# Second MLP's down pairs: order of the block splits and of one bank-freeing addition

### What is the reference?

```python
# D_MODEL = 1024, SEQ = 1024, DEPTH = 2, D_FF = 4096, float32
for layer in range(DEPTH):
    ...                                   # token mixer or attention
    h = _modulate(_rmsnorm(x, norm_g[layer, 1]), sh2, sc2)
    y = jnp.square(jax.nn.relu(h @ mlp_w_up[layer])) @ mlp_w_down[layer]
    x = x + g2[:, None, :] * y
```

### Which lines change?

Three moves of instructions, none added or removed. On both ScalarE and VectorE the split of block N4 in a group's first pair goes directly behind the split of block M22: on ScalarE ahead of the copy of weight block WA, on VectorE ahead of the two additions that follow product M21, the low part of WA and the addition of N3's product. In the last pair VectorE makes one of the four HID_LO parts, then adds M22's bank into X, and then makes the other three; before, all four came first.

```diff
@@ ScalarE, down_pairs @@
                     if j == 0:
                         b_hi(M22, g)
+                        b_hi(N4, g)
                     d_hi(q + 1, WA)
                     if refill:
                         b_hi(M11, g + 1)
-                    if j == 0:
-                        b_hi(N4, g)
                     d_hi(q + 1, W3)
@@ VectorE, down_pairs @@
                     if j == 0:
                         b_lo(M22, cut + 5)
+                    if j == 0:
+                        b_lo(N4, cut + 6)
                     done(q, 3)
                     to_x(q, 1, bank(M21), 0, 0)
                     to_x(q, 4, D_PART[:], 0, 1)
@@
                     done(q, 4)
                     dve.tensor_tensor(D_KEPT[:], bank(N3), D_KEPT[:], ALU.add).then_inc(sem["d_add"], 1)
-                    if j == 0:
-                        b_lo(N4, cut + 6)
                     to_x(q, 7, D_KEPT[:], 1, 1)
                     to_x(q, 7, D_KEPT[:], 1, 0)
                     if last:
                         cut_lo(dve, Count(t0 + UPS + 5))
-                        for i in range(4):
-                            hid_lo(Count(1), i, 1, HRAW[1])
+                        hid_lo(Count(1), 0, 1, HRAW[1])
                     if refill:
                         b_lo(M11, cut + 7)
                     if not last:
                         d_lo(q + 1, W3)
                     done(q, 5)
                     to_x(q, 6, bank(M22), 0, 1)
+                    if last:
+                        for i in range(1, 4):
+                            hid_lo(Count(1), i, 1, HRAW[1])
                     if refill:
                         b_lo(N1, cut + 8)
```

### What does the profiler show before the change?

One profiled execution on the slowest core, in us unless ns is written; L12 is line 12 of the kernel. 1 busy time (PEld: TensorE's weight loads), 2 busy tenths in 40 slices (PEclk: granted clock), 3 DMA queues, 4 the chain that ended last, 5 costly groups with the idle time before them and its releaser, 6 DMA issues. The chain is left out here.

```text
span 2561.0 us, 33801 instructions
## 1 busy us (share of the span) xinstructions
PE 2484.8 (97%) x12076; PEld 2028.1 (79%) x12076; DVE 1712.5 (67%) x2132; ACT 1041.6 (41%) x1486; POOL 149.1 (6%) x155
## 2 busy tenths in 40 slices
PE   6999999999999999999999999999999999998998
PEld 4888888888888878888898887666788888877877
DVE  6878776668876666666633545777259777588873
ACT  5553342236445431111311335777326544434321
POOL 0000000000000000000000003666000000000000
PEclk9999999999999999999999999999999999999999
DMA  6335573213444475553142364554333444734412
GB/s 256 128 136 185 192 261 117 99 58 125 163 160 152 172 272 187 186 206 135 48 151 75 112 176 136 127 128 107 123 115 107 144 158 149 270 113 151 175 43 111
DMA packets 135898, 378.54 MB, mean 148 GB/s; under 512 B 12656, under 2 KB 29040, under 8 KB 131824
## 3 DMA queue, kind: packets, MB, share of 16 engines
q1 hardware_dynamic: 135792, 377.11, 43.2%
HBM read 279.54 MB, written 97.52 MB: 147 GB/s over the span
## 5 line engine op out<-in xcount | busy, mean ns | idle before, releaser
L2435 PE MATMUL PS<-H_HI,W_HI 128*128 128x512 f32 x700 | 277.1, 396 | 3.3 <-DVE H_LO L1643 2.2
L2437 PE MATMUL PS<-H_HI,W_LO 128*128 128x512 f32 x700 | 272.9, 390 | 0.0
L2436 PE MATMUL PS<-H_LO,W_HI 128*128 128x512 f32 x700 | 272.6, 389 | 0.0
L2435 PE MATMUL PS<-HID_HI,W_HI 128*128 128x512 f32 x640 | 251.3, 393 | 7.2 <-DVE HID_LO L1869 3.3
L411 ACT ACTIVATE W_HI<-RAW 128x1024 fp32r<-128x1024 f32 x90 | 93.9, 1057 | 386.4 <-PE PS L2437 292.0
L2437 PE MATMUL PS<-HID_HI,W_LO 128*128 128x512 f32 x640 | 249.7, 390 | 0.0
L2436 PE MATMUL PS<-HID_LO,W_HI 128*128 128x512 f32 x640 | 249.7, 390 | 0.0
L1699 DVE SCALAR_TENSOR_TENSOR X<-PS,MODV,X 128x1024 f32<-128x1024 f32 x76 | 97.4, 1282 | 145.6 <-PE PS L2437 138.3
L2356 DVE TENSOR_TENSOR_SCAN KEEP<-PS,MASK 128x1024 f32<-128x1024 f32 (+3 forms) x112 | 147.6, 1349 | 46.9 <-ACT PS L1520 37.6
L2435 PEld LDWEIGHTS PS<-H_HI,W_HI 128*128 128x128 f32 x700 | 131.5, 188 | 32.9 <-DVE H_LO L1643 4.2
L2437 PEld LDWEIGHTS PS<-H_HI,W_LO 128*128 128x128 f32 x700 | 131.4, 188 | 28.3
(11 more groups left out here) (270 smaller groups left out, 5811.7 us busy)
## 6 DMA issues: line engine op xcount, KB each, us to landing
RAW<-in_wt SPq DMA_DIRECT2D x184, 512.0 KB, 4.1
MODRAW<-in_modw SPq DMA_DIRECT2D x96, 512.0 KB, 3.3
B_RAW<-block_scratch SPq DMA_DIRECT2D x21, 1024.0 KB, 8.0
hid_scratch<-TN SPq DMA_DIRECT2D x66, 256.0 KB, 2.2
HRAW<-hid_scratch SPq DMA_DIRECT2D x8, 2048.0 KB, 8.6
hid_scratch<-SCR SPq DMA_DIRECT2D x60, 256.0 KB, 2.2
x_scratch<-X SPq DMA_DIRECT2D x3, 4096.0 KB, 13.4
X<-x_scratch SPq DMA_DIRECT2D x6, 2048.0 KB, 8.7
```

The source lines that it names most:

```text
L2435: pe.matmul(dst, w_hi, m_hi, start=first, stop=False)
L2436: pe.matmul(dst, w_hi, m_lo, start=False, stop=False)
L2437: return pe.matmul(dst, w_lo, m_hi, start=False, stop=last)
```

### What were the times without the change?

| | |
|---|---|
| median of 3 runs | 2564.92 us |
| the profiled execution: its own time | 2562.76 us |
| its span | 2561.0 us |
| PE busy | 2484.8 us (97%) |
| DVE busy | 1712.5 us (67%) |
| ACT busy | 1041.6 us (41%) |
| mean granted TensorE clock | 0.996 |
| down pairs, in the span | about 2257 to 2511 us |

### What did the forecast say?

TensorE sets the pace through the down pairs, but waits for VectorE's splits in each group's first pair. Gains 6.7 (N4 waits) + 2.2 (end) + 1.6 (clock) = 10.5 us; 2564.9 - 10.5 = 2554.4 us, likely 2551.3 to 2558.3.

### Faster or slower?

The edit hardly moved the run time (-0.47%).

| | before | after |
|---|---|---|
| median (6 runs each) | 2563.53 us | 2551.34 us |
| lowest to highest | 2561.92 to 2565.44 us | 2550.78 to 2552.59 us |
| profiled execution, its own time / span | 2562.76 / 2561.0 us | 2552.59 / 2550.9 us |
| PE busy | 2484.8 us | 2485.9 us |
| mean granted TensorE clock | 0.996 | 0.995 |

The ratio of after to before is 0.9953, 95% interval 0.994 to 0.9966: between 8.7 and 15.4 us of 2563.53 us. The same work is done (33801 instructions in both), and PE's busy time is 1.1 us longer while the span is 10.1 us shorter, so over the whole span what has gone is idle time.

A forecast was written before the change was run, and what follows sets the result against it.

The forecast's parts named there:

- The waits ahead of N4: Each group's first pair: three TensorE waits for N4's low part, 5.9 us, go; with restart delay of about 0.25 us each, 6.7 us.
- The slack of the low part of WA: Second group's first pair: WA's low part, pushed back to about 2362.1, still precedes its reader at about 2363.1 by some 1 us.
- The way to a slower kernel: WA's later low part stops the next pair's first product, half clock follows in three groups: about 2569 us; slower, chance 0.02.
- The end: Last pair: TensorE's 3.13 us idle before M22's addition goes, about 1 us is lost behind remaining HID_LO parts; net 2.2 us.
- The waits for N3's and M22's blocks: Second group's first pair: the earlier waits, for N3's block and M22's block, stay; no gain counted.
- the clock given back: Half clock after two removed waits, 1.3 and 1.7 us: about 1.6 of 3.0 us comes back, since shorter waits may shift it.

### Why was the prediction right in the waits, and too small in the clock?

The main cause of the gain is VectorE's order: with it alone changed, and ScalarE's as before, the kernel took 2551.55 us beside 2563.91 us. In each group's first pair VectorE made the low part of N4's block behind four small instructions whose results TensorE needed only later, and at the end it made four HID_LO parts ahead of the one addition that let TensorE go on. Directly behind M22's split, N4's low part is ready before M22's product is over, and the three waits (2.04, 2.50 and 1.40 us) are zero in the trace. The forecast was 2554.4 us in a range of 2551.3 to 2558.3 us; measured were 2551.34 us, at the range's lower edge, 12.2 us below before where 10.5 was forecast. Of the 3.1 us between forecast and measurement, 1.4 us is the starting point (the forecast counted from 2564.92 us, the median of 3 runs; that of 6 is 2563.53), and most of the rest is clock.

- **The waits ahead of N4, forecast at 6.7 us with their restart delay: held.** With this split alone moved the kernel took 2554.49 us beside 2563.91 us, and the trace gained 3.90, 2.78 and 1.29 us over the three groups. Pure wait is seen in the second group with VectorE's order changed and ScalarE's not: there as before no matmul ran at half clock, and the stretch gained 2.77 us, where 2.50 idle and 0.25 restart were forecast. (The restart is seen before the change: the matmul behind the 2.50 us wait starts 2.89 us after the one ahead of it and the next 0.31 us later, against 0.23 us each without a wait.) With N4's split pushed one place further back than in the kernel before, the three waits grew from 5.9 to 9.7 us in all and the kernel took 2571.2 us: the place of the split sets them. One reading beside it was wrong, without weight in the sum: the forecast, like the description of the kernel before, put four splits into each group's first pair, but in group one VectorE makes only two there (M22's from 2268.55 us, N4's from 2273.81); the other two are made before the pairs begin. So group one has the wait for N4's block and neither of the earlier two.
- **The slack of the low part of WA, forecast at about 1 us: held.** With N3's product at full clock (ScalarE's order as before) WA's low part ended at 2358.93 us and its reader began at 2359.93, 1.0 us later. In the trace of the change it is 2.1 us (2359.6 and 2361.72), because N3's product ran at half clock and put TensorE 1.1 us later. No new wait appeared in either. The way to a slower kernel began there and did not open.
- **ScalarE's copy was moved too, and did next to nothing.** With its old order the kernel took 2551.55 us; group one's first pair took 0.22 us more than in the changed kernel and the third group's stretch and the end were within 0.03 us; the second group's was 1.1 us shorter, by the clock of N3's product.
- **The end, forecast at 2.2 us net without the clock: held, with two small slips that nearly cancel.** The 3.13 us idle and its restart, together about 3.4 us, went. The HID_LO parts came 1.13 us apart where TensorE uses 0.68, three times, which cost 1.35 us; the forecast's own 1.15 and 0.68 us give 1.4, but it took about 1, and it left the restart out. The last stretch gained 3.63 us, of which 1.6 us is clock and 2.0 us wait. With the end changed alone it gained 3.65 us, and the kernel took 2559.8 us.
- **The waits for N3's and M22's blocks, forecast to stay: half held.** N3's, in groups two and three, are there as before (3.7 us each). M22's in the second group (1.14 us before) was gone in the trace after, since N3's product ran at half clock and VectorE caught up meanwhile; with N3 at full clock, as in the run with ScalarE's old order, it is there with 1.16 us.
- **The mis-sized term is the clock given back: 1.6 us forecast, 2.9 us in the traces.** By stretch (each group's first pair, and the end) it is what the gain leaves over the removed waits with their restart: 3.90 - 2.3 = 1.6 in group one, 1.65 - 2.75 = -1.1 in group two, 2.44 - 1.65 = 0.8 in group three, 3.63 - 2.05 = 1.6 at the end. The forecast had taken the full price of both half-clock stretches that follow a removed wait, 1.3 and 1.7 us, and then discounted it for clock that would move elsewhere. Both came back in full: in six traces of six, half clock stood in group one's first pair where the wait for N4's block was (three traces) and not where it was gone, and so at the end with the 3.13 us wait. Half clock that was new in the second group, in N3's product, cost 1.1 us, not the 2.4 us that twelve slow matmuls take, because TensorE would have waited for M22's block behind it anyway (83.52 us, against 82.40 us with ScalarE's order as before and N3's product at full clock); and the third group's got shorter by itself. What can be laid to the change is the 3.2 us behind the removed waits. The other two, -1.1 and +0.8 us, are the chance of two executions: among the three traces with N4's split moved on VectorE, the second group's stretch differs by 1.1 us and the third's by 1.15 us. So it is in part luck that almost nothing was lost elsewhere, where the forecast had allowed 1.4 us for it.

The half-clock records start 0.43 us apart, full-clock ones 0.23 us. The Trainium skill, "TensorE: Matmul & The Clock Gate", section "Wait — 56ns, not 53.3ns?", gives 426.7 ns at 1.2 GHz and 215.7 ns at 2.4 GHz for 512 columns. The first agrees with this trace; the second is lower than the 227 ns that these matmuls take. At 227 ns the twelve matmuls of a product take 2.72 us, and that is what a split has to hide behind.

### What carries over to other kernels?

Where two engines are in balance only over several stages, look at the helper's queue at the place where the leading engine waits: list what stands ahead of the awaited instruction, find the reader of each, and move the awaited one ahead of all that has a later reader, counting the slack of what is pushed back (here 1 to 2 us for the low part of WA). Price an idle gap of TensorE, such as the 2.0 and 3.1 us ones here, as the gap and the half clock that follows it in the trace; but price half clock that falls inside a stretch where TensorE waits for the helper anyway only by what exceeds that wait. And compare traces between marks around the changed code, since the part ahead of it differed by 5.75 us between executions.

### What did the runs show of the hardware?

- Which waits of TensorE are followed by half clock (1.2 of 2.4 GHz) is not settled by their length. Behind waits of 0.15 to 1.40 us it never was, behind the 3.13 us at the end always (three traces of three: before, with N4's split alone moved, and with it pushed back). Behind the same wait of 3.66 us ahead of N3, in six traces and two groups each, it ran for 0 to about 14 matmuls: none in the second group before and with ScalarE's old order, 12 and 14 in the third group before and with the end changed alone. Behind 2.50 us there was none, behind 2.04 us it was there in both traces that had that wait, and behind the 2.70, 3.50 and 3.51 us of the kernel with N4's split pushed back it was there too. The Trainium skill, "TensorE: Matmul & The Clock Gate", section "What's actually happening", says of a kernel's start that the number of slow matmuls differs between runs of one kernel. These traces show the like in the middle of a kernel: with the same VectorE order in the pairs, N3's product in the second group had 0, about 6 and 12 of them.
- Half clock in front of a wait for another engine is partly free. In the trace with only the end changed N3's product ran at half clock, which it did not before, and the waits for M22's and N4's blocks shrank (in group two from 1.14 and 2.50 us to none and 1.07); the stretch took 85.09 us instead of 85.17.
- The part ahead of the down pairs, the same code in all kernels, reached its end between 2260.63 and 2266.38 us. Why is open.
